# Front steps over all pairs but two, with pair slots left free of them, and a load of scores that waits for its own block

**Profile.** How to read it: one execution, slowest core, us unless ns; L and a number is a source line. 1 busy time by engine, 2 the same in 40 slices (tenths; PEclk the granted TensorE clock), 3 DMA queues, 4 the chain that set the end, 5 groups by cost and what they waited for, 6 DMA issues and landing times. The chain is left out here.

```text
span 4175.1 us, 33708 instructions
## 1 busy us (share of the span) xinstructions
PE 3120.8 (75%) x9991; PEld 1716.6 (41%) x9991; DVE 3020.7 (72%) x6241; ACT 1512.8 (36%) x3580; POOL 1244.9 (30%) x1122
## 2 busy tenths in 40 slices
PE   7686768976957779978686767578877577777777
PEld 3583447663434445534232434335534222322222
DVE  1215676667867867967887998788979876666676
ACT  1212354323145644521312655354432233333333
POOL 0002121122312322313333333353323344344443
PEclk9798878987977869988797878778988699999989
DMA  5478777899977878989999999899999899999998
GB/s 220 149 276 347 300 267 288 336 388 345 416 277 282 326 286 341 405 309 397 357 422 364 350 368 336 307 367 396 413 366 405 335 419 421 417 415 415 404 371 364
DMA packets 251580, 1457.92 MB, mean 349 GB/s; under 512 B 40117, under 2 KB 74933, under 8 KB 99525
## 3 DMA queue, kind: packets, MB, share of 16 engines
q0 software_dynamic: 156672, 1140.92, 68.8%
q1 hardware_dynamic: 94724, 314.85, 19.8%
HBM read 1403.66 MB, written 52.01 MB: 349 GB/s over the span
## 5 line engine op out<-in xcount | busy, mean ns | idle before, releaser
L1839 POOL DMA_INDIRECT c_ring<-in_uv,l_idx x1088 | 1238.1, 1138 | 2906.7 <-DVE l_ysb L1744 1746.0
L1196 PE MATMUL c_p_y<-c_ring,l_diag 128*128 128x512 f32 (+1 forms) x2108 | 1208.2, 718 | 498.9 <-ACT l_diag L1382 486.9
L1728 DVE CUSTOM_DVE_ANT_0 c_ring<-c_ring,l_h_cur 128x1024 f32<-128x1024 f32 x1088 | 1301.5, 1221 | 306.1 <-DMA c_ring<-in_uv,l_idx 298.0
L1196 PEld LDWEIGHTS c_p_y<-c_ring,l_diag 128*128 128x128 f32 (+1 forms) x2108 | 423.6, 216 | 1125.2 <-ACT l_diag L1382 671.9
L1744 DVE SCALAR_TENSOR_TENSOR l_ysb<-c_ring,l_wgt,l_ysb 128x1024 f32<-128x1024 f32 x561 | 719.6, 1283 | 17.5 <-issue 1.8
L1371 ACT ACTIVATE l_gel<-l_dots 128x2 f32<-128x2 f32 x544 | 110.7, 203 | 1707.0 <-DVE l_dots L1728 1706.1
L1138 PE MATMUL c_PC<-c_area 128*128 128x128 f32 (+3 forms) x1024 | 267.6, 425 | 51.3 <-DVE c_area L1662 30.3
L1371 ACT ACT_TABLE_LOAD x212 | 272.0, 1283 | 81.7 <-DVE l_dots L1728 78.1
L1374 ACT ACTIVATE l_wgt<-l_gel,l_gw 128x1 f32<-128x1 f32 x1088 | 261.2, 287 | 17.8
L1138 PEld LDWEIGHTS c_PC<-c_area 128*128 128x128 f32 x1024 | 188.7, 207 | 127.4 <-DVE c_area L1662 35.0
L881 PE MATMUL c_PB<-c_area 128*128 128x451 f32 (+1 forms) x576 | 227.9, 552 | 9.4 <-DMA c_area<-in_w_in 9.4
(11 more groups left out here) (278 smaller groups left out, 3533.2 us busy)
## 6 DMA issues: line engine op xcount, KB each, us to landing
c_area<-in_w_gb SPq DMA_DIRECT2D x32, 2304.0 KB, 11.9
c_area<-in_w_in SPq DMA_DIRECT2D x32, 1804.0 KB, 11.6
c_area<-in_w_q SPq DMA_DIRECT2D x16, 2048.0 KB, 11.6
c_ring<-in_uv,l_idx POOLq DMA_INDIRECT x1088, 10.4
c_area<-in_w_out SPq DMA_DIRECT2D x8, 2048.0 KB, 12.1
proj<-c_area SPq DMA_DIRECT2D x64, 225.5 KB, 7.6
c_area<-proj SPq DMA_DIRECT2D x8, 1288.0 KB, 8.4
c_area<-in_x_all SPq DMA_DIRECT2D x16, 512.0 KB, 9.0
```

What stands on the lines that cost most here:

```text
L1196: ins = mm_(p_y[:T, e * 512:(e + 1) * 512], diag[:, j, :T], ring[:, j, D + e * 512:D + (e + 1) * 512], start=r == 0 and q == 0 and k == 0, ...
L1728: ins = nc.vector.tensor_tensor_reduce(out=ring[:, j, 0:D], in0=ring[:, j, 0:D], in1=h_cur[i % 2][:, :], scale=1.0, scalar=0.0, op0=ALU.mu ...
L1839: nc.gpsimd.indirect_dma_start(out=ring[:, j, :], out_offset=None, in_=t_in["uv"][:, :], in_offset=bass.IndirectOffsetOnAxis(ap=idx[:, hea ...
```

**Starting point.**

| what | value |
|---|---|
| median of 3 runs | 4173.76 us (4167.65 to 4176.51) |
| the profiled execution's own time | 4176.9 us |
| its span in the trace | 4175.1 us |
| TensorE (PE) busy | 3120.8 us, 75% |
| VectorE (DVE) busy | 3020.7 us, 72% |
| ScalarE (ACT) busy | 1512.8 us, 36% |
| GpSimd (POOL) busy | 1244.9 us, 30% |
| DMA | 1457.92 MB, mean 349 GB/s |
| of it the queue with the gathers | 1140.92 MB, 68.8% of 16 engines' span |

**Task.**

```python
def trunk_layer(x, ...):
    h = rmsnorm(x, g_attn)
    gq, gk, gv, gg, ga, fq, fk, fv, ff, mq, gates = split_cols(h @ w_in)
    o_gla, s_new = gla_recurrence(...)            # 4 heads, blocks of 64 tokens
    o_fox = fox_attention(...)                    # 8 heads x 64, causal, with forgetting
    o_mem = mem_attention(...)                    # 4 heads x 128, 256 memory tokens
    proj = jnp.einsum('nbtc,ncd->nbtd', jnp.stack([o_gla, o_fox, o_mem]), w_branch)
    x = x + jnp.einsum('btnd,nbtd->btd', sigmoid(gates), proj) @ w_out
    return x + peer_ffn(rmsnorm(x, g_ffn), peer_w_q, peer_sub_keys, peer_u, peer_v), ...

def peer_ffn(h, w_q, sub_keys, u_tab, v_tab):     # per block of 128 tokens
    q = (xb @ w_q).reshape(blk, 8, 2, 128)
    s = jnp.einsum('thpc,hpkc->thpk', q, sub_keys)          # the scores, 2 x 128 per head
    s1, i1 = lax.top_k(s[:, :, 0], 16)
    s2, i2 = lax.top_k(s[:, :, 1], 16)
    top, pos = lax.top_k(s1[..., :, None] + s2[..., None, :], 16)
    g = softmax(top)                                        # 16 experts per token and head
    a = gelu(einsum('thkd,td->thk', u_tab[idx], xb))
    return einsum('thk,thkd->td', g * a, v_tab[idx])
```

**Patch.** The front of group g+1 is spread over all pairs of group g but two. Steps called `rest` have no work: they hold pair slots free of front steps, after the first `mix` step of a group (which issues the load of the projected columns) and ahead of the gates. The free slots are 1.5 and 2.0 wide, for group 1 0.5 and 1.0. The scores of block 0 are made after five query steps, those of the others after 9, 13 and 16, where before it was 8, 12, 16 and 16. `load_sc` waits for the store of the one block that it reads. Pairs get their one or two VectorE rows by the same rule from the new plan: in groups 0, 1 and 2 VectorE adds 103, 196 and 267 rows, where it was 100, 195 and 266.

```diff
--- before.py
+++ after.py
@@ -142,21 +142,24 @@
         if t == TILES:
             steps.append((("past", -1, 0), 2.0))
             steps += [(("past", u, k), 2.0) for u in range(PAST_TILES) for k in range(2)]
-        steps += [(s, 4.5 if s[0] == "mix" else 3.0) for s in mixer_steps(t)]
+        for s in mixer_steps(t):
+            steps.append((s, 4.5 if s[0] == "mix" else 3.0))
+            if s == ("mix", GROUPS[g][0], 0):
+                steps.append((("rest", 0.5 if g == 1 else 1.5), 0.0))
+    steps.append((("rest", 1.0 if g == 1 else 2.0), 0.0))
     steps += [(("gate", g, k, b), 12 * tokens_of(g) / 600.0) for k in range(DT) for b in range(BRANCHES)]
     steps += [(("out", g, p), 7.0) for p in range(2 * n + 1)]
-    for k in range(5):
-        if k < 4:
-            steps += [(("q", g, r), 8 * tokens_of(g) / 600.0) for r in range(4 * k, 4 * k + 4)]
-        if k:
-            steps += [(("sco", g, k - 1, j), 1.5) for j in range(n)]
+    for r in range(16):
+        steps.append((("q", g, r), 8 * tokens_of(g) / 600.0))
+        if r in (4, 8, 12, 15):
+            steps += [(("sco", g, (r - 1) // 4 if r < 15 else 3, j), 1.5) for j in range(n)]
     return steps
 
 
 def make_plan():
 
 
-    plan = [(None, [s]) for s, _ in front_steps(0)]
+    plan = [(None, [s]) for s, _ in front_steps(0) if s[0] != "rest"]
     for e in range(PRE_STEPS):
         plan[e + 1] = (("pre", e), plan[e + 1][1])
     early = [steps[0] for _, steps in plan].index(("sco", 0, 3, 0))
@@ -164,8 +167,10 @@
     for g in range(len(GROUPS)):
         pairs = [("pair", i, r, q) for i in GROUPS[g] for r in range(HEADS) for q in range(pairs_of(i))]
         ahead = front_steps(g + 1) if g + 1 < len(GROUPS) else []
-        total = sum(w for _, w in ahead)
-        slots = len(pairs) - pairs_of(GROUPS[g][-1])
+        slots = len(pairs) - 2
+        slot = sum(w for _, w in ahead) / (slots - sum(s[1] for s, _ in ahead if s[0] == "rest"))
+        ahead = [(s, s[1] * slot if s[0] == "rest" else w) for s, w in ahead]
+        total = slot * slots
         done, k = 0.0, 0
         for n, pair in enumerate(pairs):
             beside = []
@@ -175,6 +180,9 @@
                 k += 1
             plan.append((pair, beside))
         assert k == len(ahead)
+        if ahead:
+            firsts = [n for n, (_, steps) in enumerate(plan) if ("sco", g + 1, 0, 0) in steps]
+            assert firsts[0] <= len(plan) - pairs_of(GROUPS[g][-1])
     plan.append((("end",), []))
     return plan
 
@@ -790,10 +798,8 @@
         def load_sc(n):
             i, r = ALL_HEADS[n]
             g = next(g for g in range(len(GROUPS)) if i in GROUPS[g])
-            if n == 0:
-                sp.wait_ge(s_cput[0], 16)
-            elif n == 2 or (r == 0 and i and i == first_of(g)):
-                scores_stored(g)
+            v = sco_unit(g, r // 2, GROUPS[g].index(i))
+            sp.wait_ge(s_cput[v % 6], 16 * (v // 6 + 1))
             sp.dma_start(sc[n % 2][:width_of(i), :], sc_sp[rows(i), r * 256:(r + 1) * 256]).then_inc(s_sc[n % 2], 16)
 
         def load_h(i):
```

**Forecast.** Outside the last tile group no single engine was taken to bound the kernel. The terms 20 + 17 + 12 + 15 - 15 gave about 49 us off 4173.8, so 4125 us, range 4085 to 4172.

**After the run.** The kernel now needs 0.73% less time.

The changed kernel took 4143.73 us in the median of 4 runs (4132.38 to 4150.66), the kernel before 4175.14 us beside it: ratio 0.9927, 95% interval 0.9899 to 0.9955. Repeated with the other experiments the ratio was 0.9942 (0.9925 to 0.9959). Between 0.58 and 0.73% are gone, 26 to 31 us by the medians. The kernel before alone spread from 4158.1 to 4183.3 us over the 23 executions of the repeat: single traces place a gain, they do not size it to a few us.

A forecast was written before the change was run, and what follows sets the result against it.

The forecast's parts named there:

- Pairs beside the front fill idle time: Front spread over six more pairs per group, filling slots where TensorE was little busy: some 5 us per group, 15 us off.
- The wait for the projected columns: Load ahead of a group's first mixer: about 43 us of waits in groups with new slots, half kept, 20 us off.
- the wait ahead of the gates: TensorE ahead of the gates, 33.3 us in three waits: pairs run while weights land, half goes, 17 us off.
- the slice at 1150 us: Profile row with VectorE busy 9.3 of 25 us, cited for TensorE's wait ahead of the gates.
- The score wait: Load of scores for a group's first head: waits go at the two later boundaries, half of 24 us shows, 12 us off.
- The price at the boundaries: Later blocks of scores run straight into the next group's opening, which then has no slack: 15 us back.
- The way to the slower side: Last pairs carry front work, VectorE falls 15 to 20 us more behind at three boundaries, removed waits were covered: 4195 us; slower 0.12.

**Why the prediction was right in direction and range, and wrong in most of its terms.**

The prediction was 4125 us, range 4085 to 4172, 49 us off; measured were 4143.7 us, 31 us off (ratio 0.9927; 0.9942 when repeated). **The main cause of the gain is that six more of group 0's pairs run beside the front of group 1, where they cost next to no time: the spreading in group 0, with the one pair slot of 62 that the plan leaves free there, is worth about 22 us.** With the spreading and the free slots kept in group 0 alone, the kernel ran at a ratio of 0.9909 (0.9893 to 0.9924); without them, with the rest of the change, at 0.9963. That is 0.54%, about 22 us. The score part (load waiting for its own block, scores made earlier) gave the other 0.37%, about 15 us. In the two later groups the spreading and the free slots gave 0.33% back, some 14 us: the whole change ran at 0.9942. That last share is the least sure, since the intervals only just part. Together they make the 0.58%, or 24 us, of the repeated run (each is a difference of neighbouring ratios, so the sum is no further proof). That the six pairs rather than the free slot do it in group 0 rests on single traces: group 0 was 25.2 us shorter with the spreading and no free slot, 5.3 us shorter with the free slot and no spreading, 35.7 and 38.3 us shorter with both; with the score part alone it was as long as before.

Against the prediction's sum, the score part stood at 12 us and gave about 15. Everything else, the free slots (20 + 17) and the spreading less its price (15 - 15), stood at 37 us and gave about 9 net: the ratio was 0.9963 without both, 0.9976 with the spreading alone, 0.9960 with the free slots alone and 0.9942 with both. So the shortfall lies there, and neither of the two pays by itself when it is applied beside every group.

Point by point:

- **Pairs beside the front fill idle time: right, but not in every group.** The prediction gave 5 us to each of three groups and took 15 back at the boundaries, no net gain. The step that failed is the even share. Cut at the last store of scores, the stretch with front in group 0 went from 582.3 to 590.8 us and the tail without front from 50.1 to 3.3: the front set the length, and six pairs more cost it 1.4 us each, while in the tail each had cost about 7.8. In group 1 they cost 4.3 us each (990.1 to 1016.0 us). In group 2 they cost 9.7 us each (1267.6 to 1326.0 us), more than the 7.5 that each took off the tail. The stretches of groups 1 and 2 include the longer openings told below, 9.0 and 8.8 us; without them a pair cost 2.8 and 8.3 us. Before the change the DMA engines were at a share of 0.84 in group 0 and 0.95 in group 2, and VectorE was busy for 67% and 86% of the stretch. Which of the two makes the pairs dear in group 2, or whether the denser order of steps does, was not tried apart. The Trainium skill's page "Perfetto Trace Analysis", under "Optimization Strategy", says that where the most contended engine changes over time, interleaving the regimes can improve a kernel. Group 0 agrees (38.3 us less), group 2 does not (13.6 us more).
- **The wait for the projected columns, 20 us expected, and the wait ahead of the gates, 17 us expected: too large, and not gains by themselves.** The waits did shrink (57.3 to 37.7 us, of which 17.6 and 19.7 belong to the first group's own front, and 33.3 to 9.7 us). The step that failed is that half of such a wait comes off the time whatever stands around it. Without the spreading the time did not follow at all: with the free slots and the score part the ratio was 0.9960, with the score part alone 0.9963. Free slots hold no work, but they push the same front steps into fewer slots; in group 2 of that kernel the stretch with front was 1294.6 us against 1273.8 without free slots. With the spreading they do help: 0.9976 without them and 0.9942 with them, intervals that do not meet, 15 us by the medians (4159.3 and 4144.3 us).
- **A row misread.** The prediction put the slice at 1150 us down to the gates. The waits of that stretch name the load of projected columns instead (TensorE 22.1 us, VectorE 14.9 us); only the slice at 1550 us stands ahead of the gates (TensorE 17.2 us). The sum was not changed by it, the picture was.
- **The score wait, 12 us expected: right in size.** The part with the earlier scores measured 0.37%, about 15 us. In the changed kernel the waits at the first heads of groups 2 and 3 (15.2 and 10.4 us) are gone, as forecast, and so is that of group 1 (16.2 us), which the prediction had staying or growing. The mechanism was only half as told: making the load wait for one block alone, with the scores made as late as before, let it go out 20 us sooner after the last store ahead of group 2, where it then took 23.9 us to land instead of 4.8, and this kernel ran at 0.9976. Its interval (0.9962 to 0.9990) overlaps that with the earlier scores, so how much the earlier scores add is open.
- **The price at the boundaries, 15 us: about right in size and place.** It stands at the openings of the next front, as forecast. By the traces, what costs it there is that the next front's first load, of its tokens, waits until all scores of the group ahead are stored: it went out 26.9 and 29.8 us ahead of the first pair of groups 1 and 2 before, and 11.1 and 8.2 us after it in the changed kernel, and ScalarE's waits for such loads rose from 9.2 to 30.9 us. That an earlier load would give the time back was not tried. The first eight pairs of groups 1, 2 and 3 took 67.0, 54.7 and 44.2 us before and 76.0, 63.5 and 45.1 us after, 19 us more in all. Before:

```profile
972.50:1039.50 67.00, 50.94 (x136) 26.58 (x136) 50.52 (x93) 23.04 (x50) 18.21 (x17) 0.86 0.94 363
2015.10:2069.80 54.70, 40.50 (x101) 18.48 (x102) 46.77 (x89) 22.41 (x51) 17.38 (x16) 0.81 0.93 365
```

After:

```profile
934.00:1010.00 76.00, 51.07 (x134) 26.24 (x135) 50.52 (x92) 23.02 (x50) 18.00 (x18) 0.78 0.90 350
1955.50:2019.00 63.50, 41.02 (x103) 18.18 (x102) 46.85 (x88) 22.52 (x50) 18.20 (x16) 0.78 0.86 343
```

- **The way to the slower side** (VectorE behind by 15 to 20 us more at all three boundaries, and the removed waits covered anyway) came in part only: the openings took 9.0, 8.8 and 0.9 us more, no tail grew, and the score part by itself did give about 15 us.

That 31 us, or 26 in the repeat, lie within the range is in part luck: 37 us were put on free slots that gave nothing without the spreading and about 15 with it, and nothing net on the spreading, which gave about 22 in group 0 and lost part of that in group 2.

**What to carry to other kernels.**

When a second stream of work is spread beside a first, ask per stage what one more unit costs there and what it costs in the tail: add the units where they are nearly free (here 1.4 us per pair beside group 0, against 7.8 in the tail), and leave them in the tail where they are not (9.7 us per pair beside group 2, against 7.5). Look too at what the end of the first stream releases: here the next front's first load moved with the last scores. A shorter wait in the list of waits is not yet time; cut the span at fixed points of the work and compare the lengths. The version that follows from this, spreading in group 0 alone, was 4132.1 us; the whole change took 4144.3 us in its repeat and 4143.7 at first.

**What the runs showed that was not expected.**

- A load issued earlier can land hardly earlier: two loads of scores took 23.9 us to land in place of 4.8 when they were issued half a microsecond after the last store in place of 20.7 us after it, with the 16 DMA engines full (share 1.01) from their issue to their landing. VectorE waited 14.8 us for them, before 15.2.
- Two parts of a change can each give nothing and give something together: 0.9976 with the spreading alone, 0.9960 with the free slots alone, 0.9942 with both, against 0.9963 with neither (the last two intervals, 0.9925 to 0.9959 and 0.9949 to 0.9978, still overlap).
